# A hybrid attention and pooling block: list scheduling by remaining path, later query weights, and score matmuls in fours

### What does this kernel compute?

```python
h = modulate(rms_norm(x, norm1_g), sh1, sc1)             # shift and scale from silu(c) @ mod_w
proj = h @ w_in                                          # q | k | v | pooling channels | gate logits
q = apply_axial_rope(rms_norm(heads(q, 16)), cos, sin)
k = apply_axial_rope(rms_norm(heads(k, 4)), cos, sin)
attn = window_attention(q, k, v, kc, vc, sink)           # 128-blocks n-1, n, n+1, and 256 context keys
p = multiscale_pool(pool_in) @ w_pool_proj
mix = (ga * (attn @ w_attn_proj) + gp * p) @ w_out
x = x + g1 * mix
h2 = modulate(rms_norm(x, norm2_g), sh2, sc2)
x = x + g2 * ((silu(a) * b) @ w_down)                    # a, b = split(h2 @ w_up)
```

### Which lines change?

`schedule` now runs the list scheduler (`forward`) once with the old priorities, and then twelve times with priorities from `backward`: that runs the same operations in reverse, on the engines that they got, and yields for each the time from its start to the end. A larger remaining time goes first; a ScalarE table change counts 10 us in these passes. Of the thirteen orders the one with the earliest modelled end is kept.

```diff
+TABWAIT = 10
+PASSES = 12
...
+        best = cur = self.forward(preds, succ, self.prio, TABPEN)
+        for _ in range(PASSES):
+            tail = self.backward(preds, succ, *cur[2:])
+            cur = self.forward(preds, succ, [-x for x in tail], TABWAIT)
+            if cur[0] < best[0]:
+                best = cur
```

The first half of the query weights (`wq0`) is loaded after modulation block 6 instead of block 1, and the loads of the halo chunk and of chunk 1 come after it:

```diff
-    load_x(4, "h")
-    load_x(1, "b")
-    dma("pool", flat(wq[0][:]), wqd[0], ("wq0",), "wq0", after=[("modab", 1)])
+    dma("pool", flat(wq[0][:]), wqd[0], ("wq0",), "wq0", after=[("modab", 6)])
+    load_x(4, "h", ("wq0",))
+    load_x(1, "b", ("wq0",))
```

Some PSUM banks of the first stage are given out differently:

```diff
-    psmod = [ps[3 + f % 4][:, 0:4].rearrange("p (w v) -> p w v", w=2) for f in range(8)]
+    psmod = [ps[4 + f % 3][:, 0:4].rearrange("p (w v) -> p w v", w=2) for f in range(8)]
...
-    n0 = chunk_norm(0, "a", 7)
-    nctx = Norm("c", CTX, 1, lambda k: hcT[:, k, :], lambda k: ("hcT", k), 7)
+    n0 = chunk_norm(0, "a", 3)
+    nctx = Norm("c", CTX, 1, lambda k: hcT[:, k, :], lambda k: ("hcT", k), 6)
...
-            vb = (2, 7)[t // 2]
+            vb = 2 + t // 2
...
-        s2, sk = spread(bones, "sq", ("psq%d" % i,), 3)
-        r2, rk = spread(permm, "vb", ("pvb%d" % i,), 5) if rp else (None, None)
+        s2, sk = spread(bones, "sq", ("psq%d" % i,), 4)
+        r2, rk = spread(permm, "vb", ("pvb%d" % i,), 6) if rp else (None, None)
...
-    v_unit(0, 1, 7)
+    v_unit(0, 1, 3)
     norm_front(nctx)
-    q_pair(0, 0, 0)
+    q_pair(0, 0, 2)
```

For query blocks 4 to 15 (chunks 1 to 3) the score matmuls of two key blocks form one operation of four matmuls on all four score banks, and their two exponentials follow; the modelled cost of a score matmul falls from 0.18 to 0.14 us:

```diff
+        def scores(*kis):
+            got = [(ki,) + s_mm(ki, ki == kis[-1]) for ki in kis]
+            for g in got:
+                s_exp(*g)
+
+        steps = ((0,), (1,), (2,), (3,), (4,)) if n < 4 else ((0, 1), (), (), (2, 3), (4,))
```

More of the change, by code:

```diff
@@ L136, in final_wait, with forward, swap, cost @@
         self.finals.append((eng, sems))
+    def forward(self, preds, succ, pr, tabpen):
+        ng = len(self.groups)
+        left = [len(p) for p in preds]
+        rt = [0.0] * ng
+        start, used, took = [0.0] * ng, [None] * ng, [0.0] * ng
+        ready = {e: [] for e in self.ENG}
+        free = {e: 0.0 for e in self.ENG}
+        wire = 0.0
+        table = None
+        order = []
+        engs = self.engs
+        def swap(g, e):
+            x = self.groups[g][0].tab
+            return e == "act" and x is not None and x != table
+        def cost(g, e, t):
+            o = self.groups[g][0]
+            c = 1.28 if swap(g, e) else 0.0
+            own = o.alts[e][1] if o.alts else self.sums[g]
+            if e == "dve" and o.sb and free["pool"] > t + 0.3:
+                own *= SHARE
+            return c + own
+        def late(g, e):
+            x = self.groups[g][0].alts
+            return rt[g] + (x[e][2] if x and len(x[e]) > 2 else 0.0)
+        for g in range(ng):
+            if left[g] == 0:
+                for e in engs[g]:
+                    ready[e].append(g)
+        end = 0.0
+        for _ in range(ng):
+            best = None
+            for e in self.ENG:
+                if not ready[e]:
+                    continue
+                now = [g for g in ready[e] if late(g, e) <= free[e]]
+                if now:
+                    g = min(now, key=lambda x: pr[x] + (tabpen if swap(x, e) else 0))
+                    t = free[e]
+                else:
+                    g = min(ready[e], key=lambda x: (late(x, e), pr[x]))
+                    t = late(g, e)
+                c = cost(g, e, t)
+                key = (t, pr[g], c)
+                if best is None or key < best[0]:
+                    best = (key, e, g, t, c)
+            _k, e, g, t, c = best
+            for e2 in engs[g]:
+                ready[e2].remove(g)
+            free[e] = t + c
+            o = self.groups[g][0]
+            if e == "act" and o.tab is not None:
+                table = o.tab
+            start[g], used[g], took[g] = t, e, c
+            done = t + c + (0.22 if e == "pe" else 0.1)
+            near = t + c + (0.0 if e == "pe" else 0.06)
+            if o.dma is not None:
+                wire = max(wire, t + c) + o.nbytes / 290000.0
+                done = near = wire + 2.0
+            end = max(end, t + c)
+            order.append(g)
+            for h in succ[g]:
+                rt[h] = max(rt[h], near if engs[h] == (e,) else done)
+                left[h] -= 1
+                if left[h] == 0:
+                    for e2 in engs[h]:
+                        ready[e2].append(h)
+        return end, order, start, used, took
@@ new lines, in backward @@
+    def backward(self, preds, succ, start, used, took):
+        ng = len(self.groups)
+        left = [len(x) for x in succ]
+        rt = [0.0] * ng
+        ready = {e: [] for e in self.ENG}
+        free = {e: 0.0 for e in self.ENG}
+        tail = [0.0] * ng
+        for g in range(ng):
+            if left[g] == 0:
+                ready[used[g]].append(g)
+        for _ in range(ng):
+            best = None
+            for e in self.ENG:
+                if not ready[e]:
+                    continue
+                now = [g for g in ready[e] if rt[g] <= free[e]]
+                if now:
+                    g = min(now, key=lambda x: -start[x])
+                    t = free[e]
+                else:
+                    g = min(ready[e], key=lambda x: (rt[x], -start[x]))
+                    t = rt[g]
+                if best is None or (t, -start[g]) < best[0]:
+                    best = ((t, -start[g]), e, g, t)
+            _k, e, g, t = best
+            ready[e].remove(g)
+            free[e] = t + took[g]
+            tail[g] = t + took[g]
+            for h in preds[g]:
+                o = self.groups[h][0]
+                if o.dma is not None:
+                    d = o.nbytes / 290000.0 + 2.0
+                elif used[h] == e:
+                    d = 0.0 if e == "pe" else 0.06
+                else:
+                    d = 0.22 if used[h] == "pe" else 0.1
+                rt[h] = max(rt[h], tail[g] + d)
+                left[h] -= 1
+                if left[h] == 0:
+                    ready[used[h]].append(h)
+        return tail
@@ L150, in schedule @@
                 succ[h].append(g)
[L151 to L186, removed]
-        glob = []
[L188 to L210, removed]
+        self.engs = [tuple(x[0].alts) if x[0].alts else (x[0].eng,) for x in self.groups]
@@ L211, in schedule @@
+        self.sums = [0.0 if x[0].alts else sum(o.cost for o in x) for x in self.groups]
+        best = cur = self.forward(preds, succ, self.prio, TABPEN)
[4 more added lines that the diff above has]
+                best = cur
+        glob = []
+        for g in best[1]:
+            ops, e = self.groups[g], best[3][g]
             if ops[0].alts:
@@ L212, in schedule @@
                 ops[0].eng, ops[0].fn = e, ops[0].alts[e][0]
[L213 to L218, removed]
             self.order[e].extend(ops)
             glob.extend(ops)
[L221 to L226, removed]
@@ L491, in mod_block @@
                                                         start=(k == 0), stop=(k == 7)),
-                     reads=[("m1b%d" % bi,), ("csil",)], writes=[PS(3 + fb % 4)], inc=(w == 1 and k == 7), cost=0.036)
+                     reads=[("m1b%d" % bi,), ("csil",)], writes=[PS(4 + fb % 3)], inc=(w == 1 and k == 7), cost=0.036)
     def mod_cols(fb):
@@ L496, in mod_cols @@
                                               in1=modb[:, fb:fb + 1].to_broadcast([128, 2]), op=ALU.add),
-             reads=[PS(3 + fb % 4), ("fcon",)], writes=[("modab", fb)])
+             reads=[PS(4 + fb % 3), ("fcon",)], writes=[("modab", fb)])
         T.op("dve", lambda e: e.scalar_tensor_tensor(out=modab[:, fb, 1, :], in0=psmod[fb][:, 1, :], scalar=1.0,
                                                      in1=modb[:, 8 + fb:9 + fb].to_broadcast([128, 2]), op0=ALU.add, op1=ALU.add),
-             reads=[PS(3 + fb % 4), ("fcon",)], writes=[("modab", fb)])
+             reads=[PS(4 + fb % 3), ("fcon",)], writes=[("modab", fb)])
         T.op("dve", lambda e: e.tensor_scalar(out=modab[:, fb, 1, :], in0=modab[:, fb, 1, :], scalar1=n1g[:, fb:fb + 1],
@@ L768, in b_scores, with s_mm @@
         qc, q0 = qT[n // 4], (n % 4) * 128
-        def s_pair(ki, kind, kbk):
+        def s_mm(ki, last):
+            kind, kbk = kbs[ki]
             sp = bctr["s"] % 2
@@ L775, in s_pair @@
             slots.append(pslot)
[L776 to L781, removed]
             for hf in range(2):
@@ L789, in s_pair, with s_exp @@
                     ps[2 * sp + hf], lhsT=lhs, rhs=qc[rows, 4 * jj:4 * jj + 4, q0:q0 + 128], start=True, stop=True),
-                    reads=[lk] + [("qT%d" % (n // 4), 4 * jj + r, n % 4) for r in range(4)], writes=[PS(2 * sp + hf)], inc=(hf == 1), cost=0.18)
+                    reads=[lk] + [("qT%d" % (n // 4), 4 * jj + r, n % 4) for r in range(4)], writes=[PS(2 * sp + hf)],
+                    inc=(last and hf == 1), cost=0.14)
+            return sp, pslot
+        def s_exp(ki, sp, pslot):
```

(10 more changed lines are left out.)

### What does the profiler show before the change?

How to read it: one execution, slowest core, us unless ns; L and a number is a source line. 1 busy time by engine, 2 the same in 40 slices (tenths; PEclk the granted TensorE clock), 3 DMA queues, 4 the chain that set the end, 5 groups by cost and what they waited for, 6 DMA issues and landing times.

```text
span 1072.4 us, 15024 instructions; the slowest of 8 cores (1064.4 to 1072.4 us)
## 1 busy us (share of the span) xinstructions
PE 992.0 (93%) x6092; PEld 466.8 (44%) x6206; DVE 499.8 (47%) x927; ACT 478.6 (45%) x640; POOL 205.9 (19%) x235
## 2 busy tenths in 40 slices
PE   1476978899999999999999999999999999999998
PEld 0233544454444444445444444444444444444443
DVE  2368786666655565644237842214421225312244
ACT  3458777687887888765226761110011110011100
POOL 1021333555434445411120000000000000000000
PEclk9568989999999999999999999999999999999999
DMA  9984367553444545920772033221042220022034
GB/s 231 296 233 118 73 115 110 99 89 51 69 60 70 83 66 81 166 51 1 235 207 49 1 60 68 40 40 20 1 89 40 40 40 1 1 40 40 1 142 172
DMA packets 24502, 90.80 MB, mean 85 GB/s; under 512 B 2672, under 2 KB 3568, under 8 KB 20976
## 3 DMA queue, kind: packets, MB, share of 16 engines
q0 software_dynamic: 16416, 53.71, 30.5%
q1 hardware_dynamic: 8016, 36.11, 9.5%
HBM read 135.14 MB, written 8.39 MB: 134 GB/s over the span
## 4 chain that ended last, share of the span: by engine, by line
PE 83%; DMA 7%; DVE 4%; ACT 3%; issue 1%; POOL 1%; SPq 0%; DVEq 0%; ACTq 0%; POOLq 0%
PE psall L1254 28%; PE psall L980 17%; PE psall L1268 14%; PE psall L1183 5%; DMA m1f<-mod 4%; PE psall L595 4%; PE psall L788 4%; PE psall L818 3%; PE psall L875 3%; DMA m2w<-mod 1%; ACT pT L791 1%; DMA wpl<-w_pl 1%; POOL qT L374 1%; PE psall L832 1%; PE psall L724 1%
## 5 line engine op out<-in xcount | busy, mean ns | idle before, releaser
L1254 PE MATMUL psall<-h2T,wu 128*128 128x512 bf16 x1379 | 303.2, 379 | 1.5
L1254 PEld LDWEIGHTS psall<-h2T,wu 128*128 128x128 bf16 x1408 | 137.7, 98 | 166.2 <-DMA wu<-w_up_p 0.3
L1257 ACT ACTIVATE sil<-psall 128x512 f32<-128x512 f32 x88 | 52.4, 596 | 338.1 <-PE psall L1254 338.1
L1258 DVE TENSOR_TENSOR actT<-psall,sil 128x512 bf16<-128x512 f32 x88 | 60.8, 691 | 234.4 <-PE psall L1254 228.5
L791 ACT ACTIVATE pT<-psall 128x1024 bf16<-128x1024 f32 x160 | 159.5, 1023 | 19.7 <-PE psall L788 19.3
L1268 PE MATMUL psall<-actT,wd 128*128 128x512 bf16 x690 | 151.7, 379 | 0.7
L1271 DVE SCALAR_TENSOR_TENSOR xacc<-psall,dotc,xacc 128x512 f32<-128x512 f32 x96 | 72.1, 751 | 80.0 <-PE psall L1268 78.5
L1268 PEld LDWEIGHTS psall<-actT,wd 128*128 128x128 bf16 x704 | 68.9, 98 | 83.1
L980 PE MATMUL psall<-hall,rg 128*128 128x512 bf16 x303 | 72.3, 380 | 1.6 <-issue 1.0
L370 POOL DMA_DIRECT2D wu<-w_up_p x22 | 11.7, 534 | 281.9 <-PE psall L1254 281.3
L796 DVE TENSOR_TENSOR pT<-pT,cmt 128x1024 bf16<-128x1024 bf16 x64 | 52.3, 817 | 25.1 <-ACT pT L791 24.7
(11 more groups left out here) (185 smaller groups left out, 1262.6 us busy)
## 6 DMA issues: line engine op xcount, KB each, us to landing
rg<-w_c POOLq DMA_DIRECT2D x60, 256.0 KB, 4.2
wu<-w_up_p POOLq DMA_DIRECT2D x22, 512.0 KB, 5.0
m1f<-mod SPq DMA_DIRECT2D x8, 1024.0 KB, 29.7
m2w<-mod POOLq DMA_DIRECT2D x16, 512.0 KB, 6.4
xacc<-xT SPq DMA_DIRECT2D x4, 2048.0 KB, 10.1
out<-xacc SPq DMA_DIRECT2D x32, 256.0 KB, 2.1
cw<-w_c POOLq DMA_DIRECT2D x6, 768.0 KB, 18.1
xsta<-xT SPq DMA_DIRECT2D x2, 2048.0 KB, 14.8
```

The lines of the kernel that those rows point to most:

```text
L1254: T.op("pe", lambda e, k=k, ab=ab: e.matmul(ps[bs + ab], lhsT=wu[us][:, ab, k, :], rhs=h2T[:, k, cc * 512:(cc + 1) * 512], start=(k == 0), ...
L1257: T.op("act", lambda e: e.activation(out=sil[si][:], in_=ps[bs], func=AF.Silu), reads=[PS(bs)], writes=[slk], tab="si")
L1258: T.op("dve", lambda e: e.tensor_tensor(out=actT[:, fi, cc * 512:(cc + 1) * 512], in0=ps[bs + 1], in1=sil[si][:], op=ALU.mult), reads=[PS( ...
```

### How long did it take before?

| | before |
|---|---|
| time, median of 3 | 1074.23 us |
| profiled execution: its own time | 1073.95 us |
| its span, slowest of 8 cores | 1072.4 us (1064.4 to 1072.4) |
| TensorE busy | 992.0 us, 93% |
| VectorE, ScalarE, GpSimd busy | 47%, 45%, 19% |
| DMA moved | 90.80 MB |
| chain that ended last | PE 83%, DMA 7%, VectorE 4%, ScalarE 3% |

### What happened to the run time?

Faster: a run takes 1.8% less time than it did.

The kernel after takes 1055.35 us (median of four executions, 1053.98 to 1057.25) against 1074.68 us before; the ratio is 0.9822 with a 95% interval of 0.9803 to 0.9841. That is 1.8% faster, some 19 us. All ratios in this document compare executions in the chip's usual state; in a slower state the cores of one die show a lower clock, and two of the four executions of the version with single score pairs, which fell in it, are left out.

The account below looks back on a forecast made before the run. TensorE was taken to bound the kernel from about 268 us on, with the loss ahead of that. Gains of 4, 8 and 4 us make 16: 1074 - 16 = 1058 us, range 1045 to 1073.

Parts of the forecast that it names:

- Late query weights: Kernel start: first query weights no longer share the DMA engines with the modulation weights; 4 us, 8 by bytes read.
- The new order: Between 54 and 268 us: list scheduling by remaining path recovers a quarter of TensorE's 32.7 idle us, 8 us.
- Joined scores: Score matmuls: joining pairs saves about 0.17 us, 48 times, 8 us; some already stand together, so 4 us.
- The way to the other side: 268 to 536 us: TensorE waits 0.4 us for exponentials at 48 joints, order gains nothing; about 1085 us; slower 0.12.

### Why was the prediction right, and where its sum was off?

The forecast was 1058 us, range 1045 to 1073, from three gains of 4, 8 and 4 us that add up. Measured was 1055.35 us, 19.1 us less than before by the ratio 0.9822. The direction, the range and the place (ahead of 268 us, where TensorE idled) hold.

The main cause is the front of the kernel: of 15.8 us that TensorE loses less, 13.8 are gained up to 230 us. Built up from the kernel before, the largest step is the late load of the query weights. With it and the first stage's new PSUM banks alone the kernel reached a ratio of 0.9916, that is 9.0 us, and putting only the load back to its early place in the kernel after cost 8.4 us. Adding the new order to the late weights brought a further 5.6 us (ratio 0.9864). With the joined scores on top come the last 4.5 us.

- **Late query weights, counted as 4 us.** The mechanism, a load that shares the DMA engines with the modulation weights, is right: with the load put late (and the new banks), ScalarE's copy of the last modulation block started at 47.0 us instead of 52.8, and a hole of 7.45 us behind the load's issue vanished. The size is off by a factor of two: 9.0 us with the old order, 7.2 with the new order (both with the banks), 8.4 for the load alone with the new order and joined scores. The prediction had 4 us by the bytes written and 8 us by the bytes read and chose the lower, since the queries need the weights soon. The upper one lies near the measured gain, but the landings were late by 5.8 us only; the rest came later, with a granted clock of 0.93 instead of 0.90 between 54 and 268 us. The Trainium skill, in "DMA: Bandwidth & Descriptors", section on queues, rings and completion order, says that each DMA engine goes round-robin between queues packet by packet; the trace agrees in that a load issued later, at 31.6 us, delays loads that were queued elsewhere by 5.8 us: the last of them landed at 52.6 us, and at 46.9 with the late load.
- **The new order, counted as 8 us.** Alone it measured 7.4 us, and 5.6 us beside the late weights. The term is about right, as a guess of a quarter of the idle time; no row before the change carried its size. Of the 7.4 us only 4.2 are less lost time on the median core; the rest is a smaller spread between the cores.
- **Joined scores, counted as 4 us.** The complete change is 4.5 us faster than the same with single pairs, but not where the term had it. Between 230 and 500 us there are 65 instead of 93 groups of score matmuls, and at the estimated 0.17 us for each group saved that is 4.8 us; but TensorE also waits 4.7 us between 230 and 482 us, and not at all with single pairs (on the slowest core), so that both lose 24.7 us there. The 4.5 us come from ahead of 230 us, where the order came out differently, and why is open. (One figure behind the 0.17 us, 0.22 us for a matmul among eight, needs the start of the instruction behind them, 338.90 us, which stands in no row shown.) The term was also taken as separate from the order, and that step failed: with the old order, late weights and joined scores the kernel took 1078.49 us, 13 us more than with the late weights alone.
- **The way to the other side** named a wait of TensorE at the joints, for the exponentials. A wait did come with the old order, at another place: mask multiplications on VectorE, up to 3.42 us long beside GpSimd's operations instead of 0.69, moved in front of the normalisation that frees the bank of the value matmuls, and TensorE waited 13.1 us for it in eight places. Its clock, 1.00 between 230 and 482 us before, was 0.98 there. With the same order and no mask multiplications that wait was 0.3 us and the time 1057.66 us. In the kernel after 4.1 us of it are left.

So 1058 and 1055 lie close partly by luck: one term was half of what it should be, another has the right size from another place, and the sum treated as independent what is not. How much of the order's gain with joined scores (23 us) is a lucky order and how much the rule of the longest remaining time first was not separated; the scheduler's model does not charge masks for GpSimd's work, so it did not avoid this wait knowingly.

### What carries over to other kernels?

Look for the hole that a load which competes at the start leaves in the landings queued before it, and price what follows that delay as well: here 5.8 us of delay came to 8 or 9 us of kernel time. When a change both regroups work and reorders engines, the gains need not add: measure the regrouping under the old order too, and check that a gain lies where the regrouped work is. Look between the operation that needs a buffer and the one that frees it; a short operation that can be held up by another engine must not stand there.

### What did the runs show of the hardware?

A VectorE operation with two SBUF inputs that starts beside a GpSimd operation on tensors in SBUF can be delayed by more than that one. The masks took up to 3.81 us in the kernel after and 3.42 us with the old order, against a median of 0.69 us; beside each mask over 2.2 us on core 0 of these two traces, GpSimd ran two or three operations back to back, and the mask ended some 0.56 us after the last of them. Without a GpSimd tensor operation beside it no mask there took over 0.70 us. No run took GpSimd's operations away; that they are the cause is read from these times. The source rows of the mask in the kernel after (duration ns min/median/max):

```profile
L856 DVE TENSOR_TENSOR pT<-pT,cmt x64: 661/693/3808, 91.2 to 480.8; 128x1024 bf16<-128x1024 bf16 x64
```

The Trainium skill, in "SBUF — State Buffer", section on the two separate sides, says that VectorE and GpSimd share a port pair under an exclusive lock, and the loser blocks for the whole of the other's instruction. The trace agrees with the blocking (0.69 us became up to 3.81), and adds that VectorE can lose to several in a row. Operations that read a PSUM input in the same stretches kept their time: the normalisation never took over 0.43 us.
